# The expert products of a two-layer MoE trunk as 512-column products, in a TensorE loop over the groups

## Chip, cores, metric

One core of one Trainium2 chip runs the program. The metric is device microseconds of one execution, the median of several runs.

## What is computed

```python
for layer in range(2):                 # SEQ 256, D 1024
    x = x + mixer(rmsnorm(x))          # layer 0: latent + forgetting attention; layer 1: retention
    x = x + hier_moe(rmsnorm(x))       # 4 groups of 8 experts, D_EXPERT 512
...
def run(args):                         # every expert, on the tokens routed to it
    xb, e = args
    hid = jax.nn.silu(xb @ w_gate[e]) * (xb @ w_up[e])
    return hid @ w_down[e]
```

Each token goes to one group and, in it, to two experts; the two results are added with their gates. All in float32. Every expert's three matrices (1024x512, 1024x512 and 512x1024, 2 MB each) are read once per layer: 96 matrices, 201 MB.

## The kernel before, in words

Both layers have an expert phase of the same code, and the change lies in it alone. SBUF holds a ring of 12 slots of one matrix ("unit") each. Units go round it in the order gate, up, down of expert 0, then of expert 1, up to 31: unit 3e+part. SP's DMA queue loads unit u (`load_expert_part`, L491) once TensorE has counted `moe_used` up to what frees that slot, that is when unit u-12 has been used (`rest_of_experts`, L502). The first 12 units lie in the ring before TensorE gets to its first expert, since the routing has to be computed first; from then on the transfers follow TensorE's releases, and TensorE follows the landings (`moe_here`).

TensorE's part (L1034 to L1169) is a loop over rounds, of which there is one at run time, with the four groups of eight experts written out in it. A group is two halves of four experts. Each half begins with the gather of its tokens (L1114: 32 token places per expert, 16 products into the PSUM banks wk[2] and wk[1]), which ACT (L1498) and DVE (L1919) copy to `xg`. Then, for each expert:

- `up_or_gate(0)` (L1130): eight k (chunks of 128 of D) times four column groups j of TensorE. Each of the 32 calls has 32 stationary columns (the tokens) and moves 128 columns of the weights; group j gets columns 128j to 128j+127 of the product and sums over all k. The gate unit's slot is freed at the end. `up_or_gate(1)` does the same for up, into the same bank wk[0].
- ACT takes the Silu of the gate (L1503), DVE multiplies it by up (L1930, `hid`) and transposes the result in 32x32 blocks (L1933, `hidT`). TensorE waits for that (L1154), frees up's slot, and runs the down product (L1163: 16 calls of 256 columns, into wk[3]). ACT (L1517) and DVE (L1944) copy the result to `ye`.

At the first expert of each half a small product spreads the gates (L1140, `g_ready`, copied by DVE L1937). At the fifth expert and at the end of a group, `combine` (L1051 in layer 0, L1058 in layer 1) adds four experts' results to the sum. The last expert of the last group has its own closing, and the next stage of the program starts when its result has been added.

ACT and DVE each run a list of the same length with all four groups written out, before and after. An ordinary 32-bit product is recorded as two passes, so that 32 calls read as x64.

In a listing of TensorE's instructions, wk0 to wk3 are PSUM banks, ring3_52 and the like the slots, ISA and REGISTER_ALU waits or counts, and x32 a run of that many calls.

Of the kernel before, what the change touches and what calls it, by code (L numbers as in the profile page):

```python
# [29 lines left out]
P = 128  # L30
# [20 lines left out]
BODY_UNITS = 3 * PER  # L51
DEEP = 4
# [72 lines left out]
def build(nc, x_in, w_in_e, ln_q_e, w_uq_e, ln_kv_e, w_ukv_e, w_out_e,  # L125
          w_out_o, w_gate, w_up, w_down, ln_f, gains_turned, w_router, b_small, units_o, consts, consts_odd, out):
    ctx = ExitStack()
    with ctx:
# [101 lines left out]
        rest = at(AT_A + 4096, "rest", [P, TC, GROUPS, PER])  # L230
        y_last = at(AT_A + 3904, "y_last", [P, SEQ])
# [402 lines left out]
        def _(pe):  # L634
# [307 lines left out]
            def experts(l):  # L942
# [87 lines left out]
                for n in ("y_ready", "combined"):  # L1030
                    pe.sem_inc(m[n], 1)
                pe.wait_ge(rounds_set[l], 1)
                nr = pe.value_load(rounds[0:1, l:l + 1], min_val=1, max_val=ROUNDS)
                with pe.Fori(0, nr) as r:  # L1034
                    for i in range(GROUPS):
                        it = r * GROUPS + i

                        def here(idx):

                            u = i * BODY_UNITS + idx  # L1040
                            pe.wait_ge(moe_here[l][moe_slot(l, u)], r * (16 * slot_loads(u)) + 16 * (u // RING + 1))

                        def combine(quad, experts_=4, chunks=range(TC)):

                            pe.wait_ge(m["y_copied"], (it * PER + 4 * quad) * 2 + (1 + 2 * experts_))
                            pe.wait_ge(m["g_copied"], it * 2 + (quad + 2))
                            rows = slice(0, 32 * experts_)
                            if l == 0:

                                for j in range(4 * chunks[0], 4 * chunks[-1] + 4):  # L1050
                                    last = nc.tensor.matmul(turned_total[j], ye[rows, j * P:(j + 1) * P], gT[rows, :],  # L1051
                                                            start=False, stop=False, skip_group_check=True)
                                if experts_ == 4:
                                    last.then_inc(m["combined"], 1)
                                return
                            for c in chunks:
                                for hf in range(2):
                                    last = nc.tensor.matmul(acc[2 * c + hf][:, :], gT[rows, tok(c)],  # L1058
                                                            ye[rows, hf * 512:(hf + 1) * 512],
                                                            start=False, stop=False, skip_group_check=True)  # L1060
                                if experts_ == 4:
                                    last.then_inc(m["combined0" if c == 0 else "combined"], 1)

                        def spread_last_gates():

                            for c in range(TC):
                                for j in range(4):
                                    last = nc.tensor.matmul(wk[1][32 * j:32 * j + 32, tok(c)], gsel[:, c, PER - 1, :],
                                                            ident, start=True, stop=True)
                            last.then_inc(m["g_last_ready"], 1)  # L1070

                        def combine_last():

                            pe.wait_ge(m["y_copied"], (it * PER + PER) * 2 + 1)
                            pe.wait_ge(m["g_last_copied"], r + 1)
                            if l == 0:

                                for i in range(2):
                                    for b in range(4):
                                        rows = slice(32 * b, 32 * b + 32)  # L1080
                                        last = nc.tensor.matmul(turned_total[2 * b + i], y_last[rows, i * P:(i + 1) * P],
                                                                g_last[rows, :], start=False, stop=False,
                                                                skip_group_check=True)
                                        if i:
                                            last.then_inc(m[f"bank{b}"], 1)
                                pe.wait_ge(m["bank3"], r + 1)
                                pe.sem_inc(m["combined"], 1)
                                return
                            for turn in range(2):
                                if turn:  # L1090
                                    pe.wait_ge(m["last_half_combined"], r * 4 + 4)
                                for c in range(TC):
                                    for j in ((c + turn) % 2, (c + turn) % 2 + 2):
                                        rows = slice(32 * j, 32 * j + 32)
                                        last = nc.tensor.matmul(
                                            acc[2 * c + j // 2][:, (j % 2) * 256:(j % 2 + 1) * 256], g_last[rows, tok(c)],
                                            y_last[rows, :], start=False, stop=False, skip_group_check=True)
                                        if turn == 0:
                                            last.then_inc(m["last_half_combined"], 1)
                                    if turn:  # L1100
                                        last.then_inc(m["combined0" if c == 0 else "combined"], 1)

                        for e in range(PER):
                            n_ = it * PER + e
                            quad = e // 4
                            if e % 4 == 0:

                                pe.wait_ge(m["sel_ready"], it * 2 + (quad + 1))
                                pe.wait_ge(m["g_copied"], it * 2 + (quad + 1))
                                for half in range(2):  # L1110
                                    b = wk[2 - half]
                                    for k in range(4):
                                        for c in range(TC):
                                            last = nc.tensor.matmul(  # L1114
# [994 lines left out]
```

## Time and profile before

| what | value |
|---|---|
| median of 3 runs | 1233.38 us (1232.7 to 1233.92) |
| the profiled execution | 1234.93 us |
| its span, first to last instruction | 1233.1 us |
| mean granted TensorE clock in it | 0.904 |
| TensorE busy in it | 940.6 us (76%), 13,310 products and as many weight loads recorded |
| moved from and to HBM in it | 456.49 MB, mean 370 GB/s |

The median is that of whole executions; the profile is of one, taken by the hardware profiler, and its times run from the start of its span. The 1.83 us between its time and its span lie around the program.

### The profile page before, as it was taken

To read this page: it belongs to the slowest core of one execution; us is meant where nothing else is said; L and a number is where in the kernel's file an instruction comes from. 1 tells how busy PE (TensorE), PEld (TensorE's weight loads), DVE (VectorE), ACT (ScalarE), POOL (GpSimd) and SP (SyncE) were. 2 spreads that over 40 slices of the span, in tenths; PEclk is the share of its full clock that TensorE was granted. 3 is DMA by queue.
4 is the path that set the end of the run, shared out by engine and by line. 5 is a ranking of instruction groups with operands and counts; after the bars stand their busy time and mean duration, and the time that the engine had idled before them with its cause. 6 is when DMAs were issued, how large, how long until landed. Compare 5 with 4: busy or idle time off the path is not lost.

```text
span 1233.1 us, 29317 instructions
## 1 busy us (share of the span) xinstructions
PE 940.6 (76%) x13310; PEld 731.4 (59%) x13310; DVE 335.7 (27%) x735; ACT 279.3 (23%) x547; POOL 36.4 (3%) x60
## 2 busy tenths in 40 slices
PE   9999868767666666758999999868757566656665
PEld 6878646545444544546798888746535454434443
DVE  3666412112111111113764554312111110111112
ACT  5654401001000000003644445411000000000002
POOL 1043000000000000000100000000000000000000
PEclk9999979889897887889999999999888797879887
DMA  9647899999999999999963534999999999999995
GB/s 334 246 189 289 331 429 426 424 427 425 426 427 424 428 426 427 426 427 421 402 239 137 205 137 166 393 428 426 425 426 426 427 426 426 427 427 426 427 425 237
DMA packets 40382, 456.49 MB, mean 370 GB/s; under 512 B 4784, under 2 KB 5952, under 8 KB 13888
## 3 DMA queue, kind: packets, MB, share of 16 engines
q1 hardware_dynamic: 40032, 454.04, 88.5%
q8 instruction: 106, 1.74, 0.6%
q0 software_dynamic: 224, 0.55, 0.2%
q14 instruction: 20, 0.16, 0.0%
HBM read 453.53 MB, written 1.05 MB: 369 GB/s over the span
## 4 chain that ended last, share of the span: by engine, by line
PE 47%; DMA 38%; another core or an unknown queue 5%; DVE 4%; issue 3%; ACT 1%; POOL 0%; SPq 0%; DVEq 0%; PEldq 0%; ACTq 0%; POOLq 0%
DMA ring<-in_w_gate 15%; PE wk L1130 12%; DMA ring<-in_w_up 12%; DMA ring<-in_w_down 8%; PE wk L1163 6%; PE wk L652 3%; PE wk L656 3%; PE wk L655 3%; PE wk L1114 3%; DMA ring<-in_units_o 2%; PE total L652 2%; PE total L656 2%; PE total L655 2%; PE wk L639 1%
## 5 line engine op out<-in xcount | busy, mean ns | idle before, releaser
L1130 PE MATMUL wk<-ring,xg 128*32 128x128 f32 x8192 | 296.3, 304 | 158.3 <-DMA ring<-in_w_up 73.9
L1130 PEld LDWEIGHTS wk<-ring,xg 128*32 128x32 f32 x8192 | 254.2, 122 | 208.8 <-DMA ring<-in_w_up 84.5
L1163 PE MATMUL wk<-ring,hidT 128*32 128x256 f32 x2048 | 161.7, 467 | 103.4 <-DMA ring<-in_w_down 69.7
L1163 PEld LDWEIGHTS wk<-ring,hidT 128*32 128x32 f32 x2048 | 73.0, 129 | 176.7 <-issue 155.5
L1930 DVE TENSOR_TENSOR hid<-wk,act_g 128x128 f32<-128x128 f32 x64 | 24.0, 375 | 418.5 <-ACT act_g L1503 418.5
L1503 ACT ACTIVATE act_g<-wk 128x128 f32<-128x128 f32 x64 | 17.7, 277 | 446.4 <-PE wk L1130 446.4
L1517 ACT ACTIVATE ye<-wk 32x256 f32<-32x256 f32 x124 | 46.2, 373 | 274.5 <-PE wk L1163 273.7
L1944 DVE COPY ye<-wk 32x256 f32<-32x256 f32 x124 | 52.6, 424 | 199.6 <-PE wk L1163 198.8
L1678 DVE TENSOR_TENSOR slot_parts<-ring,slot_parts 128x1024 fp32r<-128x1024 f32 (+1 forms) x82 | 98.2, 1246 | 27.4 <-ACT slot_parts L1349 27.2
L1349 ACT ACTIVATE slot_parts<-ring 128x1024 fp32r<-128x1024 f32 (+1 forms) x82 | 83.0, 1071 | 37.2 <-PE wk L652 18.8
L1114 PEld LDWEIGHTS wk<-sel,scaled_rows 128*128 128x128 f32 x512 | 60.7, 197 | 11.9 <-issue 9.2
L1114 PE MATMUL wk<-sel,scaled_rows 128*128 128x128 f32 x512 | 62.3, 281 | 5.2 <-PE wk L1163 3.3
L652 PE MATMUL wk<-slot_parts,x_high 128*128 128x512 f32 x128 | 52.1, 407 | 0.6 <-DVE rotated_b L1986 0.6
L656 PE MATMUL wk<-slot_parts,x_low 128*128 128x512 f32 x128 | 49.9, 390 | 0.0
L655 PE MATMUL wk<-slot_parts,x_high 128*128 128x512 f32 x128 | 49.9, 389 | 0.0
L1051 PE MATMUL total<-gT,ye 128*128 128x256 f32 (+1 forms) x128 | 32.0, 404 | 3.2 <-DVE ye L1944 3.2
L1058 PE MATMUL total<-ye,gT 128*128 128x512 f32 (+1 forms) x64 | 31.5, 635 | 3.1 <-DVE ye L1944 3.1
L1919 DVE COPY xg<-wk 128x512 f32<-128x512 f32 x16 | 11.1, 691 | 74.6 <-PE wk L1114 74.6
L1051 PEld LDWEIGHTS total<-gT,ye 128*128 128x128 f32 (+1 forms) x128 | 25.0, 201 | 9.6 <-issue 6.2
L652 PEld LDWEIGHTS wk<-slot_parts,x_high 128*128 128x128 f32 x128 | 24.1, 188 | 6.3 <-issue 1.0
L655 PEld LDWEIGHTS wk<-slot_parts,x_high 128*128 128x128 f32 x128 | 24.1, 188 | 5.6 <-issue 1.0
L652 PE MATMUL wk<-x_high,slot_parts 128*128 128x256 f32 x96 | 27.4, 285 | 0.0
(310 smaller groups left out, 1149.4 us busy)
## 6 DMA issues: line engine op xcount, KB each, us to landing
ring<-in_w_gate SPq DMA_DIRECT2D x64, 2048.0 KB, 48.9
ring<-in_w_up SPq DMA_DIRECT2D x64, 2048.0 KB, 48.9
ring<-in_w_down SPq DMA_DIRECT2D x62, 2048.0 KB, 49.0
ring<-in_units_o SPq DMA_DIRECT2D x11, 2048.0 KB, 8.7
ring<-in_w_out_o SPq DMA_DIRECT2D x4, 2048.0 KB, 7.7
ring<-in_w_in_e SPq DMA_DIRECT2D x3, 2048.0 KB, 17.5
ring<-in_w_out_e SPq DMA_DIRECT2D x2, 2048.0 KB, 17.1
ring<-in_w_down SPq DMA_DIRECT2D x4, 1024.0 KB, 47.7
```

The source lines that it names most:

```text
L652: ins = nc.tensor.matmul(dst, sh, mh, start=(k == 0 and first), stop=False, skip_group_check=True)
L655: nc.tensor.matmul(dst, sh, ml, start=False, stop=False, skip_group_check=True)
L656: last = nc.tensor.matmul(dst, sl, mh, start=False, stop=(k == n - 1 and last_one), skip_group_check=True)
L1051: last = nc.tensor.matmul(turned_total[j], ye[rows, j * P:(j + 1) * P], gT[rows, :], start=False, stop=False, skip_group_check=True)
L1058: last = nc.tensor.matmul(acc[2 * c + hf][:, :], gT[rows, tok(c)], ye[rows, hf * 512:(hf + 1) * 512], start=False, stop=False, skip_group_ ...
L1114: last = nc.tensor.matmul(b[:, k * P:(k + 1) * P], rows[:, c, 4 * half + k, :], sel[:, c, 4 * quad:4 * quad + 4, :].rearrange("p e s -> p ...
L1130: last = nc.tensor.matmul(wk[0][32 * j:32 * j + 32, part * P:(part + 1) * P], xe[:, k, :], w_[:, k, j * P:(j + 1) * P], start=(k == 0), st ...
L1163: last = nc.tensor.matmul(wk[3][32 * j:32 * j + 32, 0:256], hidT[:, k, :], wd[:, k, j * 256:(j + 1) * 256], start=(k == 0), stop=(k == 3))
L1349: nc.scalar.activation(part[h_slot][:, cols], ring[u_slot][:, cols], ACT.Copy).then_inc(done, 1)
L1517: last = nc.scalar.activation(ye[q, j * 256:(j + 1) * 256], wk[3][32 * j:32 * j + 32, 0:256], ACT.Copy)
L1678: tt(part[u_slot][:, cols], ring[u_slot][:, cols], part[h_slot][:, cols].bitcast(F32), ALU.subtract).then_inc(done, 1)
L1944: last = nc.vector.tensor_copy(ye[q, j * 256:(j + 1) * 256], wk[3][32 * j:32 * j + 32, 0:256])
```

## The change

TensorE's gate and up products are made by `in_parts` instead of `up_or_gate`. Each is now eight calls, one per k, that move all 512 columns of the weights; k%4 selects the column group, so that each group holds a partial sum, over two k, of all 512 columns. Gate goes to wk[0], up to wk[2], and each frees its slot at its end. ACT copies gate's partial sums to SBUF (`gu`, columns reordered: element k,q from column 4q+k), and TensorE adds up the four partial sums and transposes in one step, `turn`: four products with the constant "pick", of 32 moving columns each, into wk[1]. When these are done, DVE copies up's parts to the same `gu` and TensorE turns them into wk[0]. ACT's Silu reads wk[1], and DVE's multiply writes `hidT` directly; the DVE transpose is gone. The product that spreads the gates now comes after the turns, and goes to wk[2]. The last expert of the last group keeps the form of before (`in_columns`).

TensorE's four written-out groups become a loop with one group as its body, run for the first three groups, and the last group written out behind it. SP, ACT and DVE still have all groups written out.

```diff
 BODY_UNITS = 3 * PER
+LOADS = BODY_UNITS // RING
...
+gu = at(AT_A + 3904, "gate_or_up_parts", [P, 512])
...
-names = ("sel_ready", "gath_ready", "xg_copied0", "xg_copied1", "gu_ready", "silu_done", "hid_done",
+names = ("sel_ready", "gath_ready", "xg_copied0", "xg_copied1", "gate_copied", "gate_turned", "up_copied",
+         "up_turned", "last_gu_ready", "silu_done", "last_hid_done",
...
+    def turn(dst):
+        for k in range(4):
+            last = nc.tensor.matmul(dst[:, k * SLOTS:(k + 1) * SLOTS], gu[:, k * P:(k + 1) * P], C("pick"),
+                                    start=True, stop=True)
+        return last
-    with pe.Fori(0, nr) as r:
-        for i in range(GROUPS):
-            it = r * GROUPS + i
+    def group(it, r, last_group):
...
+            final = last_group and e == PER - 1
+            def weights_of(part):
+                here(3 * e + part)
+                return wide(moe_slot(l, 3 * e + part))
+            def in_parts(part):
+                w_ = weights_of(part)
+                if part == 1 and e % 4 == 1:
+                    pe.wait_ge(m["g_copied"], it * 2 + (quad + 2))
+                for k in range(DC):
+                    if part == 0 and e % 4 == 0 and k % 4 == 0:
+                        pe.wait_ge(m[f"xg_copied{k // 4}"], it * 2 + (quad + 1))
+                    j = k % 4
+                    last = nc.tensor.matmul(wk[2 * part][32 * j:32 * j + 32, :], xe[:, k, :], w_[:, k, :],
+                                            start=(k < 4), stop=(k >= 4))
+                last.then_inc(moe_used[l], 1)
+            def in_columns(part):
+                w_ = weights_of(part)
+                for k in range(DC):
                     for j in range(4):
+                        last = nc.tensor.matmul(wk[0][32 * j:32 * j + 32, part * P:(part + 1) * P],
+                                                xe[:, k, :], w_[:, k, j * P:(j + 1) * P],
+                                                start=(k == 0), stop=(k == DC - 1))
+                return last
+            if final:
+                in_columns(0).then_inc(moe_used[l], 1)
+                spread_last_gates()
+                combine(1, 3, (0,))
+                in_columns(1).then_inc(m["last_gu_ready"], 1)
+                combine(1, 3, (1,))
+            else:
+                in_parts(0)
+                in_parts(1)
+                if e == 4:
+                    combine(0)
+                pe.wait_ge(m["gate_copied"], n_ + 1)
+                turn(wk[1]).then_inc(m["gate_turned"], 1)
+                pe.wait_ge(m["up_copied"], n_ + 1)
+                turn(wk[0]).then_inc(m["up_turned"], 1)
                 if e % 4 == 0:
                     pe.wait_ge(m["gsel_ready"], it + 1)
                     for c in range(TC):
                         last = nc.tensor.matmul(
+                            wk[2][:, tok(c)], gsel[:, c, e:e + 4, :].rearrange("p e s -> p (e s)"),
                             ident, start=True, stop=True)
                     last.then_inc(m["g_ready"], 1)
+            pe.wait_ge(m["hidT_ready"], n_ + 2)
...
-                up_or_gate(0).then_inc(moe_used[l], 1)
-                up_or_gate(1).then_inc(m["gu_ready"], 1)
-                pe.wait_ge(m["hidT_ready"], n_ + 1)
-                pe.sem_inc(moe_used[l], 1)
...
+    with pe.Fori(0, nr) as r:
+        with pe.Fori(0, GROUPS - 1) as i:
+            group(r * GROUPS + i, r, False)
+        group(r * GROUPS + (GROUPS - 1), r, True)
...
-                act.wait_ge(m["gu_ready"], n_ + 1)
-                act.wait_ge(m["hid_done"], n_ + 1)
-                nc.scalar.activation(act_g, wk[0][:, 0:P], ACT.Silu
+                final = i == GROUPS - 1 and e == PER - 1
+                if final:
+                    act.wait_ge(m["last_gu_ready"], r + 1)
+                    act.sem_inc(m["gate_copied"], 1)
+                else:
+                    if i == 0 and e == 0:
+                        act.wait_ge(pool_s, G.at(f"gates{l}"))
+                    act.wait_ge(moe_used[l], n_ * 3 + (RING + 1))
+                    nc.scalar.activation(gu.rearrange("p (k q) -> p k q", k=4),
+                                         wk[0][:, :].rearrange("p (q k) -> p k q", k=4), ACT.Copy
+                                         ).then_inc(m["gate_copied"], 1)
+                    act.wait_ge(m["gate_turned"], n_ + 1)
+                act.wait_ge(m["hidT_ready"], n_ + 1)
+                nc.scalar.activation(act_g, (wk[0] if final else wk[1])[:, 0:P], ACT.Silu
                                      ).then_inc(m["silu_done"], 1)
...
-    for n in ("hid_done", "g_copied", "y_copied"):
+    for n in ("hidT_ready", "g_copied", "y_copied"):
...
-                dve.wait_ge(m["silu_done"], n_ + 1)
-                dve.wait_ge(m["y_ready"], n_ + 1)
-                by4 = lambda a: a.rearrange("p (q c) -> p q c", c=4)
-                tt(hid.rearrange("p (c q) -> p q c", c=4), by4(wk[0][:, P:2 * P]), by4(act_g), ALU.mult
-                   ).then_inc(m["hid_done"], 1)
-                dve.wait_ge(m["hid_done"], n_ + 2)
-                nc.vector.transpose(hidT.rearrange("p k s -> p (k s)"), hid).then_inc(m["hidT_ready"], 1)
+                if final:
+                    dve.wait_ge(m["silu_done"], n_ + 1)
+                    dve.sem_inc(m["up_copied"], 1)
+                    dve.wait_ge(m["y_ready"], n_ + 1)
+                    by4 = lambda a: a.rearrange("p (q c) -> p q c", c=4)
+                    tt(hid.rearrange("p (c q) -> p q c", c=4), by4(wk[0][:, P:2 * P]), by4(act_g), ALU.mult
+                       ).then_inc(m["last_hid_done"], 1)
+                    dve.wait_ge(m["last_hid_done"], r + 1)
+                    nc.vector.transpose(hidT.rearrange("p k s -> p (k s)"), hid).then_inc(m["hidT_ready"], 1)
+                else:
+                    dve.wait_ge(moe_used[l], n_ * 3 + (RING + 2))
+                    dve.wait_ge(m["gate_turned"], n_ + 1)
+                    nc.vector.tensor_copy(gu.rearrange("p (k q) -> p k q", k=4),
+                                          wk[2][:, :].rearrange("p (q k) -> p k q", k=4)
+                                          ).then_inc(m["up_copied"], 1)
+                    dve.wait_ge(m["silu_done"], n_ + 1)
+                    dve.wait_ge(m["up_turned"], n_ + 1)
+                    dve.wait_ge(m["y_ready"], n_ + 1)
+                    tt(hidT.rearrange("p k s -> p (k s)"), wk[0][:, 0:P], act_g, ALU.mult
+                       ).then_inc(m["hidT_ready"], 1)
                 if e % 4 == 0:
                     dve.wait_ge(m["g_ready"], it * 2 + (e // 4 + 1))
                     dve.wait_ge(m["combined"], it * 2 + (e // 4 + 1))
-                    nc.vector.tensor_copy(gT, wk[1][:, 0:SEQ]).then_inc(m["g_copied"], 1)
+                    nc.vector.tensor_copy(gT, wk[2][:, 0:SEQ]).then_inc(m["g_copied"], 1)
```

In TensorE's list, the second expert of a group, from its gate product to its down product. Before:

```order
L1130 MATMUL wk0<-ring3_52,xg_115 32x128 x32
L1130 MATMUL wk0<-ring5_54,xg_115 32x128 x32
L1157 ISA
L1163 MATMUL wk3<-ring10_59,hidT_120 32x256 x16
L1167 REGISTER_ALU
```

and with the change:

```order
L1146 MATMUL wk0<-ring3_52,xg_115 32x512 x8
L1140 REGISTER_ALU
L1146 MATMUL wk2<-ring5_54,xg_115 32x512 x8
L1039 MATMUL wk1<-const_62,gate_or_up_parts_129 128x32 x4
L1039 MATMUL wk0<-const_62,gate_or_up_parts_129 128x32 x4
L1184 REGISTER_ALU
L1190 ISA
L1196 MATMUL wk3<-ring10_59,hidT_120 32x256 x16
```

The 64 calls of gate and up have become 16, and eight turning products stand between up and down.

In TensorE's list, the end of a group that isn't the last and what follows it, with the change:

```order
L1196 MATMUL wk3<-ring4_53,hidT_120 32x256 x16
L1054 REGISTER_ALU
L1060 MATMUL total<-gT_122,ye_121 128x256 x8
L1205 REGISTER_ALU
L1205 COMPARE_AND_BRANCH
L1117 ISA
L1123 MATMUL wk2<-sel_116,scaled_rows_114 128x128 x8
```

The branch at L1205 is new: it goes back to the gather at the start of the body twice per layer, where before the next group's gather simply followed.

In DVE's list, the same expert, from the multiply to the copy of the result (before, the next expert's multiply stands behind it). Before:

```order
L1930 TENSOR_TENSOR hid_119<-wk0,act_g_118 128x32x4
L1932 REGISTER_ALU
L1933 STREAM_TRANSPOSE hidT_120<-hid_119 128x128
L1944 COPY ye_121<-wk3 32x256 x2
L1930 TENSOR_TENSOR hid_119<-wk0,act_g_118 128x32x4
```

and with the change:

```order
L1985 ISA
L1987 COPY gate_or_up_parts_129<-wk2 128x512
L1993 TENSOR_TENSOR hidT_120<-wk0,act_g_118 128x128
L1999 REGISTER_ALU
L2005 COPY ye_121<-wk3 32x256 x2
```

The copy of up's parts (L1987) has come in ahead of the multiply, and the transpose behind it is gone.

## Rows read from the trace of the kernel before

**Rows 1.** The page: granted clock and GB/s in 40 slices of the span.

```profile
PEclk9999979889897887889999999999888797879887
...
GB/s 334 246 189 289 331 429 426 424 427 425 426 427 424 428 426 427 426 427 421 402 239 137 205 137 166 393 428 426 425 426 426 427 426 426 427 427 426 427 425 237
```

**Rows 2.** Timeline of PE: start, length, line, tiles, records, [idle before <- releaser].

```profile
146.23 1.95 PE L1130 MATMUL wk<-ring,xg 128*32 128x128 f32 x64
...
302.66 1.64 PE L1163 MATMUL wk<-ring,hidT 128*32 128x256 f32 x20 [3.02 <-DMA ring<-in_w_down]
...
561.17 1.95 PE L1130 MATMUL wk<-ring,xg 128*32 128x128 f32 x64 [1.38 <-DMA ring<-in_w_gate]
...
796.93 1.95 PE L1130 MATMUL wk<-ring,xg 128*32 128x128 f32 x64
...
1211.83 3.38 PE L1130 MATMUL wk<-ring,xg 128*32 128x128 f32 x64 [1.80 <-DMA ring<-in_w_gate]
```

**Rows 3.** Windows: stretch, length, PE, PEld, DVE, ACT, POOL, clock, DMA share, GB/s.

```profile
146.23:240.37 94.14, 71.26 (x1385) 53.79 (x1384) 16.06 (x42) 9.60 (x27) 0.00 (x0) 0.89 0.99 415
796.93:881.19 84.26, 65.57 (x1369) 47.71 (x1368) 16.06 (x42) 9.60 (x27) 0.00 (x0) 0.94 0.98 413
300.00:400.00 100.00, 61.52 (x1080) 44.48 (x1082) 13.41 (x36) 8.07 (x22) 0.00 (x0) 0.83 1.01 426
```

**Rows 4.** Timeline of PE: one expert and the start of the next.

```profile
204.68 3.89 PE L1130 MATMUL wk<-ring,xg 128*32 128x128 f32 x128 [0.18 <-PE wk L1163]
209.93 1.93 PE L1163 MATMUL wk<-ring,hidT 128*32 128x256 f32 x32 [1.35 <-DVE hidT L1933]
212.04 3.75 PE L1130 MATMUL wk<-ring,xg 128*32 128x128 f32 x128 [0.17 <-PE wk L1163]
```

**Rows 5.** Timeline of PE: the combine and the gather that close a group.

```profile
231.19 5.68 PE L1051 MATMUL total<-gT,ye 128*128 128x256 f32 x16 [1.04 <-DVE ye L1944]
236.71 3.73 PE L1114 MATMUL wk<-sel,scaled_rows 128*128 128x128 f32 x32
```

**Rows 6.** Timeline of PE: the first of five like calls that start 0.22 us apart.

```profile
788.42 0.38 PE L1022 MATMUL wk<-asg,small 128*128 128x32 f32 x2 [0.86 <-DVE asg L1871]
```

**Rows 7.** Lines by form: count | busy us, mean ns | idle before.

```profile
L1919 DVE COPY xg<-wk 128x512 f32<-128x512 f32 x16 | 11.1, 691 | 74.6 <-PE wk L1114 74.6
L1930 DVE TENSOR_TENSOR hid<-wk,act_g 128x128 f32<-128x128 f32 x64 | 24.0, 375 | 418.5 <-ACT act_g L1503 418.5
L1999 DVE TENSOR_TENSOR sT<-wk,odd_consts 128x128 f32<-128x128 f32 x4 | 1.2, 292 | 0.9 <-DVE sT L1999 0.5 <-PE wk L1244 0.4
L1933 DVE STREAM_TRANSPOSE hidT<-hid 128x128 f32<-128x128 f32 x64 | 19.9, 311 | 2.2
...
L1503 ACT ACTIVATE act_g<-wk 128x128 f32<-128x128 f32 x64 | 17.7, 277 | 446.4 <-PE wk L1130 446.4
L1477 ACT ACTIVATE scaled_rows<-wk,small 128x512 f32<-128x512 f32 x8 | 7.7, 1120 | 0.5 <-DVE small L1838 0.5
L1572 ACT ACTIVATE sg<-wk,small 128x512 f32<-128x512 f32 x8 | 5.5, 689 | 5.1 <-PE wk L656 5.0
```

**Rows 8.** Waits of PE: 146 to 240.4, then 796.9 to 881.2 (total, times, longest).

```profile
PE wk L1130 <- issue: 10.8, 5, 4.2
...
PE wk L1130 <- issue: 6.5, 3, 2.7
```

**Rows 9.** Window behind the longest such stall, and PE's timeline in it.

```profile
173.70:180.50 6.80, 5.44 (x68) 3.20 (x68) 0.69 (x2) 0.28 (x1) 0.00 (x0) 0.50 1.01 431
...
177.31 3.52 PE L1163 MATMUL wk<-ring,hidT 128*32 128x256 f32 x32 [1.36 <-DVE hidT L1933]
```

**Rows 10.** The page: the queue that brings instructions (packets, MB, share of 16 engines).

```profile
q8 instruction: 106, 1.74, 0.6%
```

**Rows 11.** Timelines of PE and ACT behind layer 0's last expert.

```profile
566.41 1.95 PE L1130 MATMUL wk<-ring,xg 128*32 128x128 f32 x64 [0.93 <-DMA ring<-in_w_up]
...
583.90 3.90 ACT L1349 ACTIVATE slot_parts<-ring 128x1024 fp32r<-128x1024 f32 x4 [3.80 <-DMA ring<-in_units_o]
```

More of the change, by code:

```diff
@@ L1031, in experts @@
                     pe.sem_inc(m[n], 1)
+                def turn(dst):
[3 more added lines that the diff above has]
+                    return last
                 pe.wait_ge(rounds_set[l], 1)
                 nr = pe.value_load(rounds[0:1, l:l + 1], min_val=1, max_val=ROUNDS)
-                with pe.Fori(0, nr) as r:
-                    for i in range(GROUPS):
-                        it = r * GROUPS + i
[L1038 to L1061, printed above, removed]
-                                    last.then_inc(m["combined0" if c == 0 else "combined"], 1)
-                        def spread_last_gates():
-                            for c in range(TC):
-                                for j in range(4):
[L1068 to L1114, printed above, removed]
-                                                b[:, k * P:(k + 1) * P], rows[:, c, 4 * half + k, :],
-                                                sel[:, c, 4 * quad:4 * quad + 4, :].rearrange("p e s -> p (e s)"),
-                                                start=(c == 0), stop=(c == TC - 1))
-                                    last.then_inc(m["gath_ready"], 1)
-                            xe = xg[:, :, (e % 4) * SLOTS:(e % 4 + 1) * SLOTS]
-                            def up_or_gate(part):
-                                here(3 * e + part)
-                                w_ = wide(moe_slot(l, i * BODY_UNITS + 3 * e + part))
-                                for k in range(DC):
-                                    if part == 0 and e % 4 == 0 and k % 4 == 0:
-                                        pe.wait_ge(m[f"xg_copied{k // 4}"], it * 2 + (quad + 1))
-                                    for j in range(4):
-                                        last = nc.tensor.matmul(wk[0][32 * j:32 * j + 32, part * P:(part + 1) * P],
-                                                                xe[:, k, :], w_[:, k, j * P:(j + 1) * P],
-                                                                start=(k == 0), stop=(k == DC - 1))
-                                return last
-                            up_or_gate(0).then_inc(moe_used[l], 1)
@@ L1159, in experts @@
-                            for k in range(4):
-                                if final and k == 2:
-                                    pe.wait_ge(m["last_half_here"], r * 16 + 16)
-                                for j in range(4):
-                                    last = nc.tensor.matmul(wk[3][32 * j:32 * j + 32, 0:256], hidT[:, k, :],
-                                                            wd[:, k, j * 256:(j + 1) * 256],
-                                                            start=(k == 0), stop=(k == 3))
@@ L1166, in experts @@
[L1166 to L1169 removed]
+                        pe.wait_ge(m["hidT_ready"], n_ + 2)
+                        if final:
+                            pe.sem_inc(moe_used[l], 1)
+                            pe.sem_inc(m["gate_turned"], 1)
+                            pe.sem_inc(m["up_turned"], 1)
@@ new lines, in group @@
+                        here(3 * e + 2)
+                        pe.wait_ge(m["y_copied"], n_ * 2 + 1)
+                        wd = tall(moe_slot(l, 3 * e + 2))
+                        for k in range(4):
+                            if final and k == 2:
+                                pe.wait_ge(m["last_half_here"], r * 16 + 16)
+                            for j in range(4):
+                                last = nc.tensor.matmul(wk[3][32 * j:32 * j + 32, 0:256], hidT[:, k, :],
+                                                        wd[:, k, j * 256:(j + 1) * 256],
+                                                        start=(k == 0), stop=(k == 3))
```

90 lines of the change are left out of this document (74 added, 16 removed).

## The prediction

> **What bounds the kernel now.** I read the 40 slices first. In both expert phases the transfers run at 424 to 429 GB/s, slice after slice, and the granted clock isn't full [rows 1]. The reader is to see two plateaus and the mixers between. A unit is 2.097 MB, so at 426 GB/s it takes 4.92 us, and a group of 24 units 118.1 us. Then the timeline of TensorE. It begins the first expert at 146.2 us with 12 units in the ring, first waits for a landing at 302.7, and begins the final expert's gate when that lands, at 561.17; in layer 1 the same from 796.93 to 1211.83 [rows 2]. Between those two gates lie 414.9 us in either layer. TensorE needs less than that, and works off its lag: the first group took 94.14 us in layer 0 and 84.26 in layer 1, 89.2 in the mean, against 118.1 for its transfers [rows 3]. So the transfers set the end, and TensorE has slack, which the change spends.
>
> **How much slack.** From the first gate to the final one TensorE's own work is four group periods T, less what closes the last: one expert (9.5 us, below), the wait ahead of the combine (1.04), the combine itself (16 passes of 256 columns; a pass takes 0.24 at full clock, as 1.93 us for 32 in four groups side by side says [rows 4], so 3.8, where the row at lower clock has 5.68), and the next gather (3.73) [rows 5]: 18. TensorE meets the landing as long as 4T - 18 stays under 414.9, T under **108.2 us**. Each us of T above costs 4 us per layer. The sum is therefore one of T.
>
> **The change, part by part, for T.**
> - Start: 89.2, the mean of the two first groups [rows 3].
> - *An expert at full clock.* Before: 204.68 to 212.04, 7.36 us [rows 4]: 3.89 of gate and up, 1.35 of waiting for Silu, multiply and transpose, 1.93 of down, 0.2 of waiting for its end. After: gate and up move as many columns, so 3.75 as in the second row; then the turn of gate, the copy of up's parts, the turn of up and the multiply, one behind the other, since both use the buffer `gu`. A turn is four calls of 32 columns with 128-row operands; like calls start 0.22 apart and the last takes 0.38 [rows 6]: 1.05. The copy is 0.69 by DVE's plain copy of that size, the multiply 0.29 by the 128x128 multiply with plain columns (0.375 was the one with strides) [rows 7]. Handing over: 1.35 less 0.28, 0.37 and 0.31 [rows 7] leaves 0.4 with one step from DVE back to TensorE; now there are two: 0.6. Down with its end 2.1. Sum 3.75 + 1.05 + 0.69 + 1.05 + 0.29 + 0.6 + 2.1 = 9.5, so +2.2 an expert, **+17.5** a group. Gate's copy on ACT costs nothing: it has the 1.9 us of up's product for cover, and even 1.12 [rows 7] fits. Silu (0.28) runs while DVE copies up. The transpose off DVE is inside the 1.35.
> - *The copy's stride.* Both copies read PSUM every fourth element. No row shows that. The nearest is ACT's copy that writes with a stride: 1120 ns against 689 for one of its size without [rows 7], +0.43; on DVE the multiply with strides costs 375 against 292. Lower end 0, upper end double (+0.69). I take 0.43 for DVE's copy, as the row of the same size: 8 x 0.43 = **+3.4**.
> - *Instruction stalls.* TensorE stood idle for nothing but its own instructions ("issue") 10.8 and 6.5 us in the two first groups, up to 4.2 at a time [rows 8]. An expert falls from 256 records (128 products, 128 weight loads) of gate and up to 64 and 32 of turns, so these go: **-8.7**.
> - *The loop.* No branch back is taken in the phase before, so the price is bounded: nothing below; above, two full stalls. I take the longest stall (4.2) and half of it again per jump, 6.3, two jumps over four groups: **+3.2**.
> - *The clock.* Behind the 4.2 us stall the grant was 0.50 for the next 6.8 us, and down took 3.52 instead of 1.93 [rows 4, 9]. With the change each expert has 3.7 us with hardly a column moving, between up and down. If down then runs at half clock for the seven of eight experts without a combine or gather near, that is 7 x 1.6 = 11.2; before, 0.89 and 0.94 [rows 3] mean 15.4 us at half clock, busy to 0.76, already paid with 15.4 x 0.76 / 2 = 5.8. Net **+5.4**. Ends: -5.8, and +16 where the next gate is slow too (3.38 against 1.95 [rows 2], 8 x 1.4 more).
> - Sum: 89.2 + 17.5 + 3.4 - 8.7 + 3.2 + 5.4 = **110.0**, over the 108.2.
>
> Two rules of the Trainium skill bear on this. Its page "Runtime: NRT & Kernel Launch", section "Instruction fetch mechanics", says that a taken branch to a target outside the two pages at hand has to fetch it before anything executes, and advises unrolling: this speaks against the loop, and by it the +3.2 stands, whereas a jump without a fetch would give 106.8, under the bound. The same section calls the crossing of a block mostly hidden; the trace disagrees, with 10.8 us of such idle time in one group [rows 8]. Its page "Advanced Engine Details and Errata", section "Memory Cachelines", says that PSUM lines hold two float32 values and that other than contiguous access is slow: by it the stride costs, and T is 110.0, without it 106.6.
>
> **The transfers themselves.** Instructions come by the same DMA engines: 0.6% of 16 engines' span, 7.4 us [rows 10]. 62 experts lose 160 records each, 9,920 of 26,620, 37%: 2.8 us less, up to 5.6 if every unit waits for the engine that had the fetch. Up's slot is freed some 1.4 us earlier, which gives nothing while the queue is full.
>
> **The end.** 4 x 110.0 - 18 - 414.9 = 7.1 us late per layer. Layer 1: the final gate no longer waits for its landing and runs at full clock, 1.95 instead of 3.38 [rows 2]: +5.7. Layer 0: the waits behind it absorb 0.9, and ACT in the next stage waits 3.80 for a landing [rows 11], which covers some of the 6.2 left: I take half, +3.1. Sum +8.8 on the profiled 1234.93: 1243.7. That execution was 1.55 above the median of the runs, so the forecast is **1242**.
>
> **Rivals.**
> 1. *TensorE keeps pace* (the other side). T stays at 107 or under: the copy reads its stride at 0.69 (106.6), or the jump is cheap (106.8), or the clock doesn't fall (104.6, or less). Then the landings set the end as before and only the lighter instruction traffic counts: -2.8 to -5.6, in the middle 1229.2. For it: each of three uncertain terms alone is enough. Against: all three come from rows that show a cost, and DVE's copy and the turns have no cover. It decides at T = 108.2.
> 2. *Level*: T of 107.6 to 108.7, where lateness and lighter traffic cancel: 1231 to 1236.
> 3. *Far behind*: the copy at double price and the clock low into the next gate for three experts of eight: 110.0 + 8 x 0.26 + 3 x 1.4 = 116.3 at worst, at 114 23 us late per layer, with 1.4 and 3.8 + 0.9 taken off: +40, 1273. For it the 0.50 of [rows 9]; against it that the window from 300 to 400 us, where TensorE waits at every landing, still has 0.83 [rows 3].
> 4. *The change doesn't do what it says*: calls of 512 columns in different column groups don't run side by side. Sixteen passes of 0.48 are 7.7 us a product instead of 1.9, some 11 us an expert, hundreds of us in all. Against it: 64 records took 1.95 us [rows 2], 0.03 each where a pass of 128 columns alone would take 0.12.
>
> **Chances.** A measurement tells 0.2% here, 2.5 us: faster is under 1230.9, slower over 1235.9. The forecast's case (T 109 to 112.5) 0.38, TensorE keeping pace 0.37, level 0.15, far behind 0.09, rival 4 0.01. Faster 0.37, same 0.15, slower 0.48. The forecast's own range is 1236 to 1260 (T = 109: 3.1 late, half of it absorbed in layer 0; T = 112.5: 17.1 late); with the first two rivals the range is **1226 to 1260**. It leaves out the last two.
>
> **What would show it.** Right: in the after trace TensorE stops waiting for expert weights in the last group, the final gate of a layer starts after its landing, some 115 us stand between gates eight experts apart at most, DVE's copy of up's parts takes about 1.1 us, turns 1.05, "issue" hardly appears but at the loop's branch, and down often takes 3.5. Wrong: waits for landings in the third and fourth group of each layer, and GB/s at 425 to the end; then rival 1 holds, and the copy's row says whether it was the stride, the gap at the branch whether it was the jump, the granted clock whether it was the lull. If ACT's copy outlasts up's product, or DVE's next copies queue behind a late multiply, a step of the chain is missing in my sum.

## The result and the profile after

The changed kernel takes 1224.26 us in the median of four runs (1223.42 to 1224.36), against 1233.65 for the kernel before (four runs, the three of the table ahead and one of 1237.57); the ratio is 0.9915 with a 95% interval of 0.9896 to 0.9934. It is faster by 9.4 us, where 1242 was forecast and 1226 to 1260 given as the range: wrong in the sign, and the gain is larger than the rival of that sign allowed (1229.2).

The profiled execution took 1224.19 us with a span of 1222.3. From its page, the granted clock and GB/s in 40 slices, and q8, the queue that brings TensorE's instructions:

```profile
PEclk9999989798797889889999999988788887889798
...
GB/s 344 242 186 297 300 429 428 427 427 428 428 427 429 428 428 427 428 427 421 423 266 145 206 139 147 414 425 428 427 428 428 428 427 429 428 428 427 427 427 256
...
q8 instruction: 43, 0.70, 0.2%
```

The plateaus stand 1 to 2 GB/s higher than in [rows 1]. The last line is the surprise: 43 instruction fetches (packets of 16 KB that bring instructions), where there were 106 [rows 10].

The same points of TensorE's timeline as in [rows 2], and the start of every group in layer 0:

```profile
147.51 3.64 PE L1146 MATMUL wk<-ring,xg 128*32 128x512 f32 x32
...
249.59 3.64 PE L1146 MATMUL wk<-ring,xg 128*32 128x512 f32 x32
...
351.62 3.64 PE L1146 MATMUL wk<-ring,xg 128*32 128x512 f32 x32
...
427.73 2.54 PE L1146 MATMUL wk<-ring,xg 128*32 128x512 f32 x16 [2.98 <-DMA ring<-in_w_up]
...
457.92 3.64 PE L1146 MATMUL wk<-ring,xg 128*32 128x512 f32 x32
...
556.49 1.95 PE L1155 MATMUL wk<-ring,xg 128*32 128x128 f32 x64 [0.96 <-DMA ring<-in_w_gate]
...
790.27 3.64 PE L1146 MATMUL wk<-ring,xg 128*32 128x512 f32 x32
...
1200.75 1.95 PE L1155 MATMUL wk<-ring,xg 128*32 128x128 f32 x64 [0.19 <-PE wk L1196]
```

T is 102.1 us in the first group and 102.0 in the second, not 110.0. TensorE is slower than before (89.2), first waits long for a landing at 427.7 instead of 302.7, and still meets the final landing of layer 0. In layer 1 the final gate follows TensorE's own work: its landing had been complete at 1199.7, so TensorE came 1.0 us late there. From first to final gate it is now 408.98 and 410.48 us, where 414.9 stood: 5.9 and 4.4 less. That is nearly the whole gain: 10.3 of the 10.8 us between the two spans.

One expert up to its down product (the first row is the down product of the one ahead), and the copies by form:

```profile
256.62 1.93 PE L1196 MATMUL wk<-ring,hidT 128*32 128x256 f32 x32
258.73 3.64 PE L1146 MATMUL wk<-ring,xg 128*32 128x512 f32 x32 [0.17 <-PE wk L1196]
262.30 1.08 PE L1039 MATMUL wk<-const,gate_or_up_parts 128*128 128x32 f32 x8
264.23 1.18 PE L1039 MATMUL wk<-const,gate_or_up_parts 128*128 128x32 f32 x8 [0.85 <-DVE gate_or_up_parts L1987]
265.93 3.17 PE L1196 MATMUL wk<-ring,hidT 128*32 128x256 f32 x32 [0.52 <-DVE hidT L1993]
```

```profile
L1987 DVE COPY gate_or_up_parts<-wk 128x512 f32<-128x512 f32 x62 | 42.9, 691 | 321.9 <-PE wk L1039 321.9
L1993 DVE TENSOR_TENSOR hidT<-wk,act_g 128x128 f32<-128x128 f32 x62 | 18.0, 291 | 82.0 <-PE wk L1039 82.0
...
L1547 ACT ACTIVATE gate_or_up_parts<-wk 128x512 f32<-128x512 f32 x62 | 37.0, 597 | 128.3 <-PE wk L1146 128.3
```

The chain is the one that was drawn: gate and up in 3.64, turn, copy, turn, multiply, down. From 258.73 to the start of down are 7.2 us, in which the second turn took 1.18 for 1.08; with 1.08 and a down of 2.1 with its end, an expert is 9.2 at full clock. The copies cost 691 and 597 ns, no more than plain ones of that size: DVE's 691 stands in [rows 7], and ACT's in the kernel before is

```profile
L1498 ACT ACTIVATE xg<-wk 128x512 f32<-128x512 f32 x16 | 9.6, 597 | 55.4 <-PE wk L1114 55.4
```

Behind the lull between up and down, down takes 3.17 here instead of 1.93, and the window of the second group has a granted clock of 0.85 (full speed, 2.4 GHz, for some 70% of the time and 1.2 GHz for the rest), where the first groups before had 0.89 and 0.94 [rows 3].

```profile
249.59:351.62 102.03, 89.86 (x746) 50.02 (x745) 18.53 (x42) 14.17 (x34) 0.00 (x0) 0.85 1.01 428
```

### The profile page after: what moved, and what is told of

It reads as the page before. It is cut to its first block, busy times and chain, and to the rows that moved or that the text cites. A ratio compares the mean times of both kernels' runs of the same rounds, so it can differ in the third digit from the quotient of the medians.

```text
span 1222.3 us, 19667 instructions
## 1 busy us (share of the span) xinstructions
PE 1071.1 (88%) x8350; PEld 686.4 (56%) x8350; DVE 355.0 (29%) x735; ACT 316.7 (26%) x609; POOL 36.5 (3%) x60
## 3 DMA queue, kind: packets, MB, share of 16 engines
HBM read 453.53 MB, written 1.05 MB: 372 GB/s over the span
## 4 chain that ended last, share of the span: by engine, by line
PE 72%; DMA 15%; DVE 7%; issue 2%; another core or an unknown queue 1%; ACT 1%; POOL 0%; DVEq 0%; SPq 0%; PEldq 0%; ACTq 0%; POOLq 0%
PE wk L1146 16%; PE wk L1196 13%; DMA ring<-in_w_up 12%; PE wk L1039 9%; PE wk L1123 4%; PE wk L655 3%; PE wk L659 3%; PE wk L658 3%; DVE gate_or_up_parts L1987 3%; PE total L1067 2%; DMA ring<-in_units_o 2%; PE total L655 2%; PE total L1060 2%; PE total L659 2%; PE total L658 2%
## 5 line engine op out<-in xcount | busy, mean ns | idle before, releaser
L1146 PE MATMUL wk<-ring,xg 128*32 128x512 f32 x1984 | 245.1, 631 | 41.8 <-DMA ring<-in_w_up 27.0
L1196 PE MATMUL wk<-ring,hidT 128*32 128x256 f32 x2048 | 195.7, 548 | 24.9 <-DVE hidT L1993 23.6
L1039 PEld LDWEIGHTS wk<-const,gate_or_up_parts 128*128 128x128 f32 x992 | 127.8, 200 | 109.5 <-DVE gate_or_up_parts L1987 59.1
L1039 PE MATMUL wk<-const,gate_or_up_parts 128*128 128x32 f32 x992 | 140.5, 287 | 52.2 <-DVE gate_or_up_parts L1987 52.2
L1146 PEld LDWEIGHTS wk<-ring,xg 128*32 128x32 f32 x1984 | 62.7, 114 | 197.8 <-issue 138.0
L1196 PEld LDWEIGHTS wk<-ring,hidT 128*32 128x32 f32 x2048 | 83.1, 148 | 102.0 <-issue 92.1
L1987 DVE COPY gate_or_up_parts<-wk 128x512 f32<-128x512 f32 x62 | 42.9, 691 | 321.9 <-PE wk L1039 321.9
L1547 ACT ACTIVATE gate_or_up_parts<-wk 128x512 f32<-128x512 f32 x62 | 37.0, 597 | 128.3 <-PE wk L1146 128.3
L1123 PEld LDWEIGHTS wk<-sel,scaled_rows 128*128 128x128 f32 x512 | 62.6, 202 | 13.5 <-issue 10.8
L1993 DVE TENSOR_TENSOR hidT<-wk,act_g 128x128 f32<-128x128 f32 x62 | 18.0, 291 | 82.0 <-PE wk L1039 82.0
```

The source lines that it names most:

```text
L1039: last = nc.tensor.matmul(dst[:, k * SLOTS:(k + 1) * SLOTS], gu[:, k * P:(k + 1) * P], C("pick"), start=True, stop=True)
L1123: last = nc.tensor.matmul(b[:, k * P:(k + 1) * P], rows[:, c, 4 * half + k, :], sel[:, c, 4 * quad:4 * quad + 4, :].rearrange("p e s -> p ...
L1146: last = nc.tensor.matmul(wk[2 * part][32 * j:32 * j + 32, :], xe[:, k, :], w_[:, k, :], start=(k < 4), stop=(k >= 4))
L1196: last = nc.tensor.matmul(wk[3][32 * j:32 * j + 32, 0:256], hidT[:, k, :], wd[:, k, j * 256:(j + 1) * 256], start=(k == 0), stop=(k == 3))
L1987: nc.vector.tensor_copy(gu.rearrange("p (k q) -> p k q", k=4), wk[2][:, :].rearrange("p (q k) -> p k q", k=4)).then_inc(m["up_copied"], 1)
```

## The experiments

Two questions: where 10 us come from if TensorE itself got slower, and whether the sum of T with its edge was right.

**Products without the loop.** The four groups written out, the new products kept.

```diff
-                    with pe.Fori(0, GROUPS - 1) as i:
+                    for i in range(GROUPS - 1):
                         group(r * GROUPS + i, r, False)
```

> The changed kernel's products, with TensorE's four groups written out again instead of the loop. Theory A (the time went with the instruction fetches: the page counts 106 of them before and 43 after, and a unit lands when the slowest DMA engine is through): without the loop each group is fetched anew, so some 22 to 24 fetches per expert phase instead of 42 before and 11 after; about 60% of the gain stays, 1227 us. Rival B (the shorter products did it, the loop is for nothing): 1224.3, like the changed kernel. Rival C (the loop did it by itself): 1233.

Measured 1227.24 us (ratio 0.9949, 0.9936 to 0.9961), with 67 fetches. 6.4 of the 9.4 us stay without the loop; the loop is worth the other 3.

**The loop without the products.** The kernel before, with its first three groups as a loop.

```diff
-                    for i in range(GROUPS):
-                        it = r * GROUPS + i
+                    with pe.Fori(0, GROUPS - 1) as i:
+                        group(r * GROUPS + i, r, False)
+                    group(r * GROUPS + (GROUPS - 1), r, True)
```

> The kernel before, with TensorE's first three groups as a loop and its products as they were. Theory A: a group of the old products is some 2,600 instructions; if what TensorE keeps at hand is smaller than that, every iteration is fetched anew, fetches stay near 106 and the time near 1233 us, with a stall at each jump. If it were kept, fetches would fall to about 60 and the time to 1226. Rival B (shorter products): 1233 in either case. Rival C (the loop by itself): 1224 to 1226 and fetches that do not matter.

Measured 1236.04 us (1.0021, 1.0011 to 1.0031), slower than before. The page and TensorE's waits of this kernel (L1112 is the gather, L1128 the gate and up products; "issue" is waiting for nothing that the profile shows), and its timeline at the first jump:

```profile
q8 instruction: 114, 1.87, 0.6%
```

```profile
PE wk L1128 <- issue: 31.9, 15, 3.5
PE wk L1112 <- issue: 10.5, 4, 3.3
```

```profile
230.64 5.43 PE L1049 MATMUL total<-gT,ye 128*128 128x256 f32 x16 [1.06 <-DVE ye L1947]
238.77 3.81 PE L1112 MATMUL wk<-sel,scaled_rows 128*128 128x128 f32 x32 [2.70 <-issue]
```

Each of the four jumps back costs 2.6 us of idle time in front of the gather, and the body is fetched again in every iteration (46 fetches from the first refilled slot to the last unit of each expert phase, where the kernel before has 42). In the changed kernel the gather follows the combine with nothing between:

```profile
240.24 5.85 PE L1060 MATMUL total<-gT,ye 128*128 128x256 f32 x16 [0.98 <-DVE ye L2005]
245.93 3.73 PE L1123 MATMUL wk<-sel,scaled_rows 128*128 128x128 f32 x32
```

A group of the old products has 1,385 products and 1,384 weight loads [rows 3], one of the new 746 and 745. So a body of 1,491 is kept between iterations, one of 2,769 isn't: in layer 0 of the changed kernel TensorE's queue brings nothing between 239.2 and 463.0 us, from the end of the first group to the last one. The Trainium skill, "Runtime: NRT & Kernel Launch", "Instruction fetch mechanics", gives TensorE room for 2,048 instructions; the two runs agree, with 1,491 kept and 2,769 not. The same section of the Trainium skill says that a taken branch to a target outside the two pages at hand has to fetch it first; that holds for the larger body (2.6 us a jump) and not for the smaller one (no gap and no fetch).

**Fetches that aren't TensorE's.** POOL, idle there, runs a list of counts in each expert phase.

```diff
+            def idle_list(l):
+                pool.wait_ge(pool_s, G.at(f"gates{l}"))
+                for n in range(4096):
+                    pool.sem_inc(listed, 1)
...
             gating(0)
+            idle_list(0)
```

> The changed kernel, and POOL, idle in the expert phases, runs a list of 4,096 counts of a semaphore that nobody waits for, at the start of each expert phase: 16 more instruction fetches per phase that TensorE has nothing to do with. Theory A (a fetch delays the weights): 31 fetches saved were worth 4.4 to 6.0 us per phase, so 16 should cost 2.3 to 3.1 per phase, 1229 to 1230.5 us in all. Rival E (only TensorE's own stalls at a fetch matter): 1224.3, no change.

Measured 1260.15 us: 36 us slower than the changed kernel, far over the 5 to 6 expected, and the miss is what explains the case. The page counts 64 more fetches, on queue q14 (of 8 KB: 22 and 0.18 MB in the changed kernel, 86 and 0.70 here), and windows at the end of layer 1, in which the last weights arrive (length, PE, PEld, DVE, ACT, POOL, clock, DMA share, GB/s), show how they are paid:

```profile
q14 instruction: 86, 0.70, 0.1%
```

```profile
1222.00:1226.00 4.00, 3.02 (x16) 0.60 (x16) 1.52 (x6) 0.33 (x1) 0.00 (x0) 0.50 0.99 414
1226.00:1230.00 4.00, 2.74 (x23) 0.68 (x19) 0.00 (x0) 0.60 (x1) 0.00 (x0) 0.93 0.60 247
1230.00:1234.00 4.00, 2.63 (x24) 2.06 (x27) 0.98 (x2) 0.28 (x1) 0.00 (x0) 0.92 0.06 26
...
1238.00:1242.00 4.00, 3.88 (x77) 2.38 (x68) 0.42 (x1) 0.00 (x0) 0.00 (x0) 1.00 0.06 27
```

A share of 0.06 is one engine of sixteen. Fifteen are through by about 1230; one goes on alone until about 1248. A unit has landed only when its slowest engine is through, so each of POOL's 32 fetches in a phase cost about 18 us / 32 = 0.56. In the kernel before the same stretch shows half of the engines left over, for some 6 us; in the changed kernel no such step:

```profile
1212.00:1214.00 2.00, 2.00 (x44) 1.80 (x44) 0.00 (x0) 0.00 (x0) 0.00 (x0) 0.50 0.81 338
1214.00:1216.00 2.00, 2.00 (x45) 1.60 (x38) 0.27 (x1) 0.00 (x0) 0.00 (x0) 0.80 0.50 211
1216.00:1218.00 2.00, 2.00 (x24) 0.89 (x26) 0.16 (x1) 0.00 (x0) 0.00 (x0) 1.00 0.51 201
1218.00:1220.00 2.00, 2.00 (x58) 1.56 (x47) 0.17 (x1) 0.46 (x2) 0.00 (x0) 1.00 0.50 209
```

```profile
1204.00:1206.00 2.00, 1.62 (x15) 0.55 (x14) 0.00 (x0) 0.00 (x0) 0.00 (x0) 1.00 0.99 399
1206.00:1208.00 2.00, 1.07 (x40) 1.07 (x43) 0.00 (x0) 0.00 (x0) 0.00 (x0) 1.00 0.74 305
1208.00:1210.00 2.00, 2.00 (x26) 1.06 (x16) 0.69 (x2) 1.20 (x2) 0.00 (x0) 1.00 0.23 90
```

The traces show it unit by unit as well. A unit's semaphore is counted up sixteen times, and I take each count as one engine's share landed, since one late count goes with the share of 0.06 and eight with 0.50. These are the counts of up of the last expert in layer 1, the last unit that is loaded whole, in us:

| kernel | first eight counts | last eight | fetches of TensorE since the first refilled slot |
|---|---|---|---|
| before | 1206.7 to 1209.3 | 1214.7 to 1216.7 | 42 |
| loop without products | 1207.2 to 1209.2 | 1214.9 to 1217.3 | 46 |
| products without loop | 1203.6 to 1206.4 | 1206.6 to 1208.8 | 23 |
| changed | 1200.2 to 1202.2 | 1202.2 to 1204.6 | 11 |
| changed, with POOL's list | 1221.4 to 1222.5 | seven to 1224.5, one at 1242.4 | 11 |

From the first refilled slot to this unit the earliest counts lie 401.1 to 401.8 us apart in all five, in both layers; the latest 410.1 to 410.5 before and with the loop alone, 403.7 to 404.5 in the changed kernel. So only the late engines differ: the undisturbed transfers are as fast in every version.

With eight engines behind, a 16 KB fetch costs one eighth of its time: 0.6% of 16 engines' 1233 us over 106 fetches is 1.1 us each, 0.14 per fetch. 63 fewer make 8.8 us, against the 9.4 measured; 39 fewer make 5.5, against 6.4; 24 fewer (the loop's part) 3.4, against 3. By the counts the price is a little higher: before, the late eight fell 7.1 us further behind during the 42 fetches of a phase, 0.17 each or 1.4 on its engine. POOL's 0.56 also is more than the 0.31 that one of its packets took in the trace. Either fetch thus held its engine up for some 0.3 us longer than its own packet lasted; why isn't shown.

**Up's slot freed late.**

```diff
-                            last.then_inc(moe_used[l], 1)
+                            last.then_inc(m["up_made"] if part else moe_used[l], 1)
...
                         pe.wait_ge(m["hidT_ready"], n_ + 2)
+                        pe.sem_inc(moe_used[l], 1)
```

> The changed kernel with the up slot freed where it was before, when the hidden values are ready, some 4 us after the up product. Theory A: the transfers have ten units queued by then and lose nothing; 1224.3 us within 1, at most a little lost at the start of the phase. Rival D (the earlier release of up keeps the transfers fed and brings about half of the gain): 1228 or more.

Measured 1224.03 us (0.9923, 0.991 to 0.9936; single runs from 1222.97 to 1227.45), with 43 fetches: the earlier release is worth nothing that can be measured.

**The edge of T.** Gate's turn made twice, in every expert (the diff) or in every other one (`if e % 2 == 0`).

```diff
+                            if True:
+                                turn(wk[1])
                             turn(wk[1]).then_inc(m["gate_turned"], 1)
```

> The changed kernel with the turn of gate made twice in each of the 62 experts, into the same place: 1.08 us more of TensorE's time per expert and nothing else. Theory A (TensorE has slack up to a group period T of some (409 + 18) / 4 = 107 us and had 102.0 in the changed kernel's second group): T becomes 110.6, TensorE ends 4 x 110.6 - 18 - 409 = 15 us late in each expert phase, 1250 us in all, a few us less where the next stage absorbs some. Rival F (TensorE is far from being the bound): 1224 to 1226.

> The same for every other expert only: T becomes 106.3, under the 107. Theory A: the transfers still set the end, 1224 to 1226 us. Rival G (there is no such edge, every us that TensorE needs more is paid): half of what turn_twice costs.

Measured 1275.65 us for every expert and 1225.83 for every other one. The window of the second group in each, from gather to gather (every expert first):

```profile
254.36:370.40 116.04, 103.80 (x810) 61.33 (x808) 18.54 (x42) 14.17 (x34) 0.00 (x0) 0.79 1.01 428
```

```profile
248.63:354.45 105.82, 93.60 (x777) 53.78 (x776) 18.53 (x42) 14.15 (x34) 0.00 (x0) 0.85 1.01 428
```

The edge is real: 3.8 us more of T cost nothing that can be measured, 14.0 cost 51 us. The expected size was half of it, and the clock is the likely reason: where it stayed at 0.85, 4.3 us of added turns became 3.8; where it fell to 0.79, 8.6 became 14.0. With T as measured, 4 x 116.0 - 18 - 409 is 37 us per phase at most; the first group took 111.7, so some 30. In the trace the final gate of layer 0 starts at 585.50, 29.0 later than in the changed kernel, and waits for TensorE alone (layer 1 adds 21.6):

```profile
585.50 1.95 PE L1155 MATMUL wk<-ring,xg 128*32 128x128 f32 x64 [0.19 <-PE wk L1198]
```

**The stride on the other side.** The copies read PSUM in order and write SBUF with the stride (DVE's is shown, ACT's is changed alike).

```diff
-                                nc.vector.tensor_copy(gu.rearrange("p (k q) -> p k q", k=4),
-                                                      wk[2][:, :].rearrange("p (q k) -> p k q", k=4)
+                                nc.vector.tensor_copy(gu.rearrange("p (k q) -> p q k", k=4),
+                                                      wk[2][:, :].rearrange("p (q k) -> p q k", k=4)
```

> The changed kernel with the two copies walking the PSUM bank in order and writing SBUF with a stride of 128 elements, instead of reading PSUM every fourth element and writing in order: same result. Theory H (what the row of 1120 ns, from which the prediction took its price, paid was its strided write; a strided read of PSUM is free): ACT's copy rises from 597 to about 1100 ns and DVE's from 691 to about 1000; T rises by 8 x 0.3 = 2.5 to 104.5, under 107, and the time stays 1224 to 1225. Rival I (a stride costs nothing in either direction for a plain copy): 597 and 691.

Measured 1223.86 us (0.9907, 0.9887 to 0.9927), the copies at

```profile
L1987 DVE COPY gate_or_up_parts<-wk 128x512 f32<-128x512 f32 x62 | 63.5, 1024 | 309.4 <-PE wk L1039 309.4
...
L1547 ACT ACTIVATE gate_or_up_parts<-wk 128x512 f32<-128x512 f32 x62 | 67.7, 1092 | 126.3 <-PE wk L1146 126.3
```

So these copies pay for a strided write into SBUF, 0.33 on DVE and 0.50 on ACT, and nothing for a strided read of PSUM. T didn't rise by the 2.5 us that were expected; the second group, from gather to gather, is

```profile
247.56:349.38 101.82, 86.96 (x745) 49.36 (x744) 21.20 (x42) 18.17 (x34) 0.00 (x0) 0.88 1.01 428
```

TensorE waits 0.34 us longer for DVE's copy in an expert, but its products take 2.9 us less in the group than in the changed kernel, at a granted clock of 0.88 instead of 0.85. So the time stays as was expected, but not by the expected T, and the longer lull didn't lower the clock.

**An earlier start of the transfers**, the one version that might have beaten the changed kernel (written for the one round that runs here).

```diff
+                sp.wait_ge(half_used[l], 1 + l * GROUPS)
+                load_half(l, 0, half_here[l])
+                sp.wait_ge(moe_used[l], RING + 1)
+                load_half(l, 1, moe_here[l][moe_slot(l, RING)])
...
+                                if part == 0 and e == 0 and k == 3:
+                                    last.then_inc(half_used[l], 1)
```

> The changed kernel with the first unit that is loaded into a freed slot, in each expert phase, loaded in two halves: the first half as soon as the first four of the eight gate products of the first expert are done. The transfers stand still until then with all 12 slots full, so they start about 0.95 us earlier per phase. Theory A (the transfers, back to back from there on, set the end): 1222.3 us. Rival J (the 0.95 us is lost again in the next lull or in the unevenness of the engines): 1224.2.

Measured 1224.37 us (0.9912, 0.9893 to 0.993; single runs from 1220.85 to 1226.11). No gain over the changed kernel can be told, nor excluded, and none of these versions is measurably faster than it. In the profiled execution the final gate of layer 0 starts at 558.1, 1.9 us after its landing, so TensorE's last experts had become what it waited for.

## Why the prediction was wrong

**What bounds.** Right: the transfers set the end before and, but for the 1.0 us in layer 1, after, and TensorE has an edge in T. T from 102 to 106 ends at 1224 to 1226, the one of 112 to 116 at 1276, so it lies between 106 and 112; 108.2 was said.

**T.** The sum gave 110.0, measured 102.0. This step had the sign wrong: the forecast added 8.8 us for lateness over the edge, and there was none to speak of. *The copy's stride* (+3.4) is 0: the step that took its price from ACT's row of 1120 ns failed. That row writes with a stride, this copy reads with one, and the reversed copy shows that only the write is paid. The Trainium skill's page "Advanced Engine Details and Errata", section "Memory Cachelines", wants every two consecutive elements of PSUM contiguous for best throughput, and names matmuls as what suffers; for these copies the trace disagrees, with 691 and 597 ns, as plain ones. *The loop* (+3.2) is 0 as well: the sum took a jump back to be a fetch. It is one for a body of 2,769 recorded instructions (2.6 us each) and none for this one. *The expert* at full clock is 9.2 instead of 9.5: gate and up are 3.64, and the waits of 0.85 and 0.52 leave 0.39 for handing over where I had 0.6. That is 8 x 0.3 = 2.4. Without these three the sum gives 101.0; so the stalls that vanish (-8.7), the turns (1.08 for 1.05), DVE's copy and the clock's term together were within 1 us. The clock did fall, to 0.85; that the lull alone does it, as the sum had it, isn't shown, since the reversed copies made the lull longer and the clock was 0.88.

**The transfers themselves.** This step, "-2.8 to -5.6", had the size wrong, and the forecast itself gave it no place. Two things were wrong in it. First, the number of fetches. I took 37% off, in proportion to TensorE's records, and that is what the products do by themselves (67 for 106); with the loop it is 59%, since its second and third iteration fetch nothing. The loop stood in my sum as a cost alone. Second, the price. I spread a fetch over sixteen engines, and put a fetch on the slowest engine only as an upper end of twice that. It lies on one engine, some engines get them and others don't, and the weights wait for the slowest: 0.14 to 0.17 us of the time per fetch of TensorE's, 0.56 for a half-sized one of POOL's. So the 1229.2 of rival 1, the case that came true, was 5 us too slow.

**Rival 2 to 4** didn't come. The 512-column products do run side by side: 3.64 us for gate and up. Of the end, layer 1 is as drawn, with the final gate at full clock and not waiting for its landing, and layer 0 still waits (0.96).

**What isn't settled.** Why TensorE's fetches fall on half of the engines and POOL's on one isn't shown by any row; that they do is read from the shares of 0.50 and 0.06 and from the counts of the landings. Nor is it shown why a fetch costs its engine more than its own packet. The cost per fetch was worked out from times of 43, 67 and 106 fetches, and the 114 of the loop alone (2.4 us over before, 1.1 by this price) has the jump stalls in it.

## To carry to other kernels

Where weights stream at the full rate of the DMA engines, count instruction fetches as traffic: price each as its time on one engine divided by the engines that take such fetches in turn (eight for TensorE's here, one for POOL's), not by all sixteen, since a transfer ends with its slowest engine. A loop on TensorE pays twice, by fetching nothing after the first iteration and by a free jump, if the body is small enough to stay; here 1,491 recorded instructions were and 2,769 weren't, so shorter products and the loop were worth more together (9.4 us) than the products alone (6.4) and the loop alone, which lost 2.4. And before a strided copy is priced by another row, see on which side the stride lies.

## What the runs showed that was not expected

- An idle engine that only counts a semaphore can cost 36 us: POOL's 64 fetches of 8 KB held one DMA engine back, which had its share of the last whole unit in at 1242.4, while fifteen had theirs by 1224.5.
- A jump back over 1,491 recorded TensorE instructions left no gap; over 2,769 it left 2.6 us.
- A PSUM read of every fourth element costs ACT and DVE nothing (597 and 691 ns); the same stride in the SBUF write takes 1092 and 1024.
- 8.6 us of added small products per group became 14.0, with a granted clock of 0.79 instead of 0.85; half as many left the clock at 0.85 and cost 3.8.
